# A decoder step on one core: the paged rows of the samples compressed in 32 units of eight pages, 18 of them inside the prompt's attention

## Chip, core and metric

The kernel runs on one core of a Trainium2 chip. The metric is the device time of one launch in microseconds (us), lower is better. The core has a matrix engine (TensorE, PE), a vector engine (VectorE, DVE), a scalar engine (ScalarE, ACT), a general engine (GpSimd, POOL) and a queue that mostly issues transfers (SyncE, SP). Matmuls write into PSUM, which has eight banks here: one bank is 128 partitions x 512 fp32. SBUF is the on-chip memory of the other operands.

## What is computed

One layer of a decoder with two groups of heads, for a prompt of 512 tokens and for eight samples that decode eight tokens each behind 4096 stored ones. The change touches one part, the compression of a sample's stored rows (`compress`). A sample's past lies in 32 pages of 128 rows, chosen by a page table. 16 consecutive rows make a segment; each compressed key and value comes from two neighbouring segments by a first layer (64 hidden units for keys, 64 for values), a SiLU and a second layer:

```python
def compress(rows, pe, w1, w2, k_norm):
    ...
    w1r = w1.reshape(2, 2, CMP_STRIDE, A_DH, CMP_HID)
    per = jnp.einsum('bnjcgd,cxjdh->bnxcgh', seg, w1r)
    bias = jnp.einsum('cxjd,cxjdh->ch', pe.reshape(2, 2, CMP_STRIDE, A_DH), w1r)
    hid = per[:, :-1, 0] + per[:, 1:, 1] + bias[:, None, :]
    out = jnp.einsum('bncgh,chd->bncgd', jax.nn.silu(hid), w2)
    return rms_norm(out[:, :, 0], k_norm), out[:, :, 1]
```

`per[..., 0]` is what a segment gives as the first of a pair, `per[..., 1]` as the second, so the sum takes the second part shifted by one segment. With the compressed keys a sample's queries choose 16 blocks of the past, attend to these, to the compressed rows and to a window of 512 rows (`nsa_combine`); the prompt does the same with its own rows. The stored rows don't depend on anything that the step computes.

## The kernel before

The stages run one after the other: `project_in` (to about 760 us), `mlstm_heads` (to 951), `compress_prompt` (955 to 985), `attend_prompt` (985 to 1204), `attend_samples` (1207 to 1739), `project_out` (1742 to the end). Each writes one list of instructions per engine by hand; what an engine does next is fixed, and the engines meet at semaphores.

*Prompt's attention* (`attend_prompt`, L1180). The loop runs over 64 "duos" d: a pair of heads f (eight of them), selected or window keys y (two), and a tile of 128 queries qt (four). For each, PE computes `scores(d + 2)` (L1242 and the causal mask L1245) two duos ahead, turns the probabilities of duo d (L1257, `turned`), and every four duos multiplies with the values (L1268, L1273, `values`). DVE takes the maximum (L1368), inverts the sums and scales (L1377); ACT exponentiates (L1329) and then copies the turned probabilities of the duo before from PSUM (L1314, `copied`). The scores have four PSUM banks, the turned probabilities two, the output two. SP loads the gates of a pair of heads (`az_scratch`), stores its result (`cat_scratch`), and issues four pages of sample 0 for each pair of heads (L1220), 32 pages into the buffer `wide`.

*Samples* (`attend_samples`, L1402). The hidden sums of a sample are 32 steps (`hidden`, L1515): two halves of 16 pages x two halves of a row's columns x eight weight blocks; a step is one fp32 matmul 128x128 by 128x512, which the trace shows as two records. Two PSUM banks take them in turn. After each eight steps ACT splits the bank (`split`, L1692 and L1693): the first part of the pair goes to `first`, the second to `second`. DVE adds both and the bias (`hidden_sum`, L1769), ACT makes the sigmoid in three passes (L1701 to L1705), DVE multiplies (`hidden_gated`, L1775), and PE applies the second layer (`second_layer`, L1526); ACT copies keys and values out, DVE normalizes the keys (L1831), PE turns them (`keys_turned`, L1534).

Sample 0 does its 32 steps ahead of everything. From then on the hidden sums of sample b + 1 stand among the work of sample b:

```python
            for i in range(4):
                hidden(0, i, range(8))
            ...
                window_scores(b)
                hidden(c, 0, range(8))
                ...
                second_layer(b)
                hidden(c, 1, range(8))
                keys_turned(b)
                hidden(c, 2, range(0, 2))
                compressed_scores(b)
```

with c = b + 1. The rest of `hidden(c, 2)` and `hidden(c, 3)` stands among the compressed scores, the window and the nine parts of the selected scores (`scores(b, j)`, L1600). The last sample has none.

A sample's selected keys and values are 32 more page loads into `s_kv`, which exists once. SP issues its quarters 0 and 2 and all pages that are compressed; ACT issues quarters 1 and 3 (`load_kv`, which calls `load_pages`, L1908: eight loads of a page number into a register, then eight transfers), quarter 3 right behind the first exponentials of a cycle, once the sample before is through with its values.

Of the kernel before, what the change touches and what calls it, by code (L numbers as in the profile page):

```python
# [50 lines left out]
NGATE = 2 * MH + 3 * AH  # L51

# [1028 lines left out]

def compress_prompt(nc, B, a):

    NC = NCMP_P
    with Semaphores(nc) as sem, ExitStack() as ctx:
# [8 lines left out]
        pbias, ph, pk, pv, pt = ps("cp_pbias", [P, 1]), ps("cp_ph", [P, 2, CH]), ps("cp_pk", [32, KV * AD]), ps("cp_pv", [P, KV * AD]), ps("cp_pt", [P, 2, 32])  # L1094
        loaded, biased, hid_done, split, summed_up, exp_done, hid_ready = (sem(n) for n in (
# [5 lines left out]
        @block.sync  # L1101
        def _(sp):
            sp.dma_start(B.cw1[:], a["cmp_w1"]).then_inc(loaded, 16)
            sp.dma_start(cpe[:], a["cmp_pe"]).then_inc(loaded, 16)
            sp.wait_ge(loaded, 32)

        @block.tensor
        def _(pe):
# [7 lines left out]
            for c in range(2):  # L1116
                for k in range(8):
                    last = nc.tensor.matmul(ph[:, c, 0:P], B.cw1[:, c, k, :], B.cmpin[:, :, k * 64 + c * 32:k * 64 + c * 32 + 32],
                                            start=k == 0, stop=k == 7)
                last.then_inc(hid_done, 1)  # L1120
            pe.wait_ge(hid_ready, 1)
# [7 lines left out]
            last.then_inc(kv_done, 1)  # L1129
            pe.wait_ge(k_ready, 1)  # L1130
# [5 lines left out]
        def _(act):  # L1136
# [11 lines left out]
            s_.activation(gate[:], hid[:], ACT.Exp, bias=B.hbias_neg[:, 0:1], scale=-1.0).then_inc(exp_done, 1)  # L1148
            act.wait_ge(ms_ready, 1)
# [3 lines left out]
            s_.activation(B.kcT[:, :, 0:NC], pt[:, :, 0:NC], ACT.Copy)  # L1153

        @block.vector
        def _(dve):
# [20 lines left out]
            v.tensor_tensor(kn, kn, B.knw[0:NC, 0:AD].unsqueeze(1).to_broadcast([NC, KV, AD]), ALU.mult).then_inc(k_ready, 1)  # L1177


def attend_prompt(nc, B, a, o):  # L1180
# [5 lines left out]
    ND = len(duos)  # L1186
    with Semaphores(nc) as sem, ExitStack() as ctx:
# [6 lines left out]
        az, cat = sb("a_siluz", [P, 4, TP]), sb("a_cat", [P, 2, TP])  # L1194
        pS, pT, pO = ps("a_pS", [P, 2, 2, CH]), ps("a_pT2", [P, 2, CH]), ps("a_pO", [P, 2, CH])
        az_in, stored = [sem(f"a_az_in{i}") for i in range(4)], [sem("a_stored0"), sem("a_stored1")]
# [9 lines left out]
        @block.sync  # L1206
        def _(sp):
            def gate(f):
                if f >= 4:
                    sp.wait_ge(out_ready, f - 3)  # L1210
                sp.dma_start(az[:, f % 4, :], B.az_dram[f, :, 0:TP]).then_inc(az_in[f % 4], 16)

            for f in range(4):
                gate(f)
            for f in range(NF):
                first = f * (NPG // NF)
                numbers = [sp.value_load(B.ptab[0:1, first + i:first + i + 1], min_val=0, max_val=a["pages"].shape[0] - 1)
                           for i in range(NPG // NF)]
                for i, page in enumerate(numbers):
                    sp.dma_start(B.comp[:, first + i, :],  # L1220
                                 a["pages"][bass.ds(page, 1), :, 0:CH].rearrange("x p c -> p (x c)")).then_inc(B.comp0_in, 16)
                sp.wait_ge(out_ready, f + 1)
                sp.dma_start(B.cat_dram[8 + f, :, 0:TP], cat[:, f % 2, :]).then_inc(stored[f % 2], 16)
                if f + 4 < NF:
                    gate(f + 4)
            for i in range(2):
                sp.wait_ge(stored[i], 16 * NF // 2)

        @block.tensor
        def _(pe):  # L1230
# [29 lines left out]
            def values(k):  # L1260
                f, y = k // 2, k % 2
                vt = (B.vsel, B.vwin)[y]
                if y == 0:
                    if f >= 2:
                        pe.wait_ge(out_ready, f - 1)
                    for g2 in range(2):
                        g, j = head(f, g2)
                        mm(pO[64 * g2:64 * g2 + 64, f % 2, :], B.vblk[:, g, j, :], pcT[:, g, :], start=True, stop=False)  # L1268
                pe.wait_ge(t_copied, 4 * k + 4)
                for i in range(4):  # L1270
                    for g2 in range(2):
                        g, j = head(f, g2)
                        last = mm(pO[64 * g2:64 * g2 + 64, f % 2, i * P:TP], vt[:, i, g * AD:(g + 1) * AD],  # L1273
# [14 lines left out]
            for g in range(KV):  # L1288
                pe.wait_ge(c_prob, g + 1)
# [15 lines left out]
        def _(act):  # L1305
# [14 lines left out]
            for g in range(KV):  # L1320
                act.wait_ge(ct_done, g + 1)
                s_.activation(pcT[:, g, :], pT[:, g % 2, :], ACT.Copy).then_inc(ct_ready, 1)
            for d in range(ND):
# [7 lines left out]
                if d >= 1:  # L1331
                    copied(d - 1)
            copied(ND - 1)

        @block.vector
        def _(dve):
# [42 lines left out]
            def output(f):  # L1379
                dve.wait_ge(o_done, 2 * f + 2)  # L1380
                dve.wait_ge(az_in[f % 4], 16 * (f // 4 + 1))
                if f >= 2:
                    dve.wait_ge(stored[f % 2], 16 * (f // 2))
                v.tensor_tensor(cat[:, f % 2, :], pO[:, f % 2, :], az[:, f % 4, :], ALU.mult).then_inc(out_ready, 1)
# [7 lines left out]
            for d in range(ND):  # L1392
# [4 lines left out]
                if d % 8 == 2 and d >= 8:  # L1397
                    output(d // 8 - 1)
            output(NF - 1)


def attend_samples(nc, B, a, o):  # L1402

    NC, NQ, QP, HP = NCMP_S, PAST // CH, NPG // 4, NPG // 2
    NH, PARTS = KV * NC, NQ + 1
    with Semaphores(nc) as sem, ExitStack() as ctx:
        sb = lambda n, s, d=F32: ctx.enter_context(nc.sbuf_tensor(n, s, d))
        ps = lambda n, s: ctx.enter_context(nc.psum_tensor(n, s, F32))
        comp, kvp = B.comp, sb("s_kv", [P, NPG, CH])
        wnd, cw1, cw2 = sb("s_wnd", [P, 2 * 2 * WIN]), sb("cw1_sample", [P, 2, 8, P]), sb("s_cw2", [P, P])  # L1410
        SC = sb("s_scores", [P, PAST + TSA])
        first, second = sb("s_first", [P, KV * PAST // SEG]), sb("s_second", [P, KV * PAST // SEG])
# [17 lines left out]
        gate = second[:, 0:NH]  # L1430
        half = lambda gp: slice(64 * gp, 64 * gp + 64)
        pS, pT, pO, pH = (ps(n, [P, 2, CH]) for n in ("s_pS", "s_pT", "s_pO", "s_pH"))
        kv_in, comp_in = [sem(f"s_kv_in{i}") for i in range(4)], [sem(f"s_comp_in{i}") for i in range(2)]
        cw1_in, az_in, wnd_in, stored = sem("s_cw1_in"), sem("s_az_in"), sem("s_wnd_in"), sem("s_stored")
# [9 lines left out]
        h_done, h_split, hid_sum, sig_ready, hid_ready, kv_done, kc_copied, ms_ready, rstd_ready, kcn_ready, kt_done, kcT_ready = (  # L1444
            sem(n) for n in ("s_h", "s_hsplit", "s_hsum", "s_sig", "s_hid", "s_kvd", "s_kcc", "s_ms", "s_rstd", "s_kcnr", "s_kt", "s_kcTr"))
# [8 lines left out]
        def _(sp):  # L1454
            kept = {}

            def numbers(c, i):
                return sp.value_load(B.ptab[0:1, c * NPG + i:c * NPG + i + 1], min_val=0, max_val=a["pages"].shape[0] - 1)

            def compression(c, part):  # L1460
                for i in range(part * HP, (part + 1) * HP):
                    page = numbers(c, i)
                    if i // QP in (0, 2):
                        kept[c, i] = page
                    sp.dma_start(comp[:, i, :], a["pages"][bass.ds(page, 1), :, 0:CH].rearrange("x p c -> p (x c)")).then_inc(comp_in[part], 16)

            def keys_values(b, q):
                for i in range(q * QP, (q + 1) * QP):
                    page = kept.pop((b, i)) if b else numbers(b, i)
                    sp.dma_start(kvp[:, i, :], a["pages"][bass.ds(page, 1), :, CH:2 * CH].rearrange("x p c -> p (x c)")).then_inc(kv_in[q], 16)  # L1470

            sp.dma_start(cw1[:], a["cmp_w1"]).then_inc(cw1_in, 16)
# [796 lines left out]
```

## Time and profile before

| | |
|---|---|
| time, median of 3 runs (lowest to highest) | 2225.0 us (2224.63 to 2225.61) |
| span of the profiled execution | 2219.7 us |
| PE busy, share of the span | 2029.5 us, 91% |
| PE's weight loads, busy | 1639.7 us, 74% |
| DVE busy | 837.3 us, 38% |
| ACT busy | 697.2 us, 31% |
| POOL busy | 50.5 us, 2% |
| moved by DMA | 315.14 MB, 142 GB/s in the mean |
| page loads for the compression (`wide<-pages`) | 256 of 256.0 KB |
| page loads of selected keys and values (`s_kv<-pages`) | 256 of 256.0 KB, half from SP, half from ACT |

The profile is of one execution of the kernel on its core. A matmul row gives how often it ran or how many rows were merged (x), its tile (rows of the weights * columns of the weights, then rows x columns of what streams through), and in brackets how long the engine had stood before and what released it. Busy time of PE covers what its records span; weight loads are a row of their own (PEld) and can lie under a running matmul. The granted clock (PEclk) is a share of 2.4 GHz: 0.5 is the lower of the two levels, 1.2 GHz.

### The profile page before, as it was taken

The page shows a single profiled execution, that of the slowest core. Times are in us where ns is not written, and L with a number is a line of the kernel's source. Part 1 is how long each engine was busy: PE and PEld are TensorE (multiplying, and loading weights), DVE is VectorE, ACT ScalarE, POOL GpSimd, SP SyncE. Part 2 cuts the span into 40 slices and gives each one's busy share as a digit, 9 for nine tenths or more (in the row PEclk, how much of TensorE's full clock was granted, in tenths as well). Part 3 has the DMA queues.
Part 4 walks back from the last instruction along what each step waited for, and adds up shares of the span by engine and source line. Part 5 has one row for each costly group of instructions (what it writes and reads, how often), then busy time and mean ns, then how long its engine had stood idle before and what let it go on. Part 6 is the DMA issues. An engine that isn't in the chain of part 4 may idle for free. (4 is left out here: it accounts for less than half of the span.)

```text
span 2219.7 us, 36405 instructions
## 1 busy us (share of the span) xinstructions
PE 2029.5 (91%) x14465; PEld 1639.7 (74%) x14465; DVE 837.3 (38%) x1664; ACT 697.2 (31%) x1328; POOL 50.5 (2%) x99
## 2 busy tenths in 40 slices
PE   7999999999999799968997799999996699999998
PEld 7999999999999455655554344444443599989998
DVE  6233235433332344526654134333333422242332
ACT  6332223333332222205663223332232312142222
POOL 0000000000000100000000000000000001100000
PEclk9999999999999788858998999999997899999999
DMA  5552233333331433220113868888974642223220
GB/s 191 163 186 80 86 100 98 107 98 105 106 102 61 157 141 140 82 106 29 58 62 125 268 209 288 293 302 302 313 247 152 227 149 76 81 86 107 93 79 22
DMA packets 163707, 315.14 MB, mean 142 GB/s; under 512 B 18893, under 2 KB 68430, under 8 KB 160466
## 3 DMA queue, kind: packets, MB, share of 16 engines
q1 hardware_dynamic: 143656, 278.98, 37.8%
q10 hardware_dynamic: 19882, 33.83, 4.3%
q8 instruction: 115, 1.88, 0.4%
q14 instruction: 54, 0.44, 0.1%
HBM read 280.75 MB, written 40.26 MB: 145 GB/s over the span
## 5 line engine op out<-in xcount | busy, mean ns | idle before, releaser
L250 PE MATMUL mm<-x_hi,w_hi 128*128 128x288 f32 x1696 | 368.5, 299 | 14.1 <-DVE w_lo L381 14.1
L250 PE MATMUL mm<-x_hi,w_lo 128*128 128x288 f32 x1696 | 363.9, 296 | 0.0
L250 PE MATMUL mm<-x_lo,w_hi 128*128 128x288 f32 x1696 | 363.6, 296 | 0.0
L250 PEld LDWEIGHTS mm<-x_hi,w_hi 128*128 128x128 f32 x1696 | 274.5, 189 | 15.7 <-issue 12.5
L381 DVE TENSOR_TENSOR w_lo<-w_raw,w_hi 128x1024 fp32r<-128x1024 f32 x106 | 129.8, 1225 | 385.3 <-ACT w_hi L280 385.3
L250 PEld LDWEIGHTS mm<-x_hi,w_lo 128*128 128x128 f32 x1696 | 273.8, 189 | 0.0
L250 PEld LDWEIGHTS mm<-x_lo,w_hi 128*128 128x128 f32 x1696 | 273.8, 189 | 0.0
L1515 PE MATMUL s_pH<-wide,cw_sample 128*128 128x512 f32 x512 | 244.5, 619 | 16.1 <-DMA wide<-pages 13.4
L2002 PE MATMUL o_mm<-o_feat_hi,o_w_hi 128*128 128x288 f32 x1024 | 224.0, 301 | 24.0 <-DVE o_feat_lo L2077 17.8
L2002 PE MATMUL o_mm<-o_feat_lo,o_w_hi 128*128 128x288 f32 x1024 | 220.1, 297 | 0.0
L280 ACT ACTIVATE w_hi<-w_raw 128x1024 fp32r<-128x1024 f32 x106 | 112.0, 1057 | 343.3 <-PE mm L250 343.2
L2002 PE MATMUL o_mm<-o_feat_hi,o_w_lo 128*128 128x288 f32 x1024 | 219.7, 296 | 0.0
L1515 PEld LDWEIGHTS s_pH<-wide,cw_sample 128*128 128x128 f32 x512 | 94.4, 196 | 133.1 <-issue 115.7
L2002 PEld LDWEIGHTS o_mm<-o_feat_hi,o_w_hi 128*128 128x128 f32 x1024 | 167.5, 191 | 26.7 <-issue 23.3
L2002 PEld LDWEIGHTS o_mm<-o_feat_lo,o_w_hi 128*128 128x128 f32 x1024 | 166.6, 191 | 0.0
L2002 PEld LDWEIGHTS o_mm<-o_feat_hi,o_w_lo 128*128 128x128 f32 x1024 | 166.3, 191 | 0.0
L2071 DVE TENSOR_TENSOR o_w_lo<-o_w_raw,o_w_hi 128x2048 fp32r<-128x2048 f32 x32 | 73.4, 2292 | 112.0 <-ACT o_w_hi L2032 112.0
L1754 ACT ACTIVATE s_scores<-s_scores,s_mx 128x512 f32<-128x512 f32 (+1 forms) x72 | 48.3, 671 | 115.7 <-DVE s_mx L1870 115.0
L1329 ACT ACTIVATE a_p<-a_pS,a_nmax 128x128 f32<-128x128 f32 (+3 forms) x128 | 66.2, 524 | 16.8 <-DVE a_nmax L1368 16.8
L2032 ACT ACTIVATE o_w_hi<-o_w_raw 128x2048 fp32r<-128x2048 f32 x32 | 60.8, 1900 | 20.0 <-DMA o_w_raw<-w_out 20.0
L1600 PE MATMUL s_pS<-s_kv,qblk 128*64 128x512 f32 x256 | 65.9, 629 | 1.1 <-DVE s_mx L1865 0.6
L1876 DVE COPY s_probT<-s_pT 128x512 f32<-128x512 f32 x64 | 43.4, 687 | 60.9 <-PE s_pT L1613 60.9
(404 smaller groups left out, 2291.8 us busy)
## 6 DMA issues: line engine op xcount, KB each, us to landing
wide<-pages SPq DMA_DIRECT2D x256, 256.0 KB, 3.6
w_raw<-w_in SPq DMA_DIRECT2D x106, 512.0 KB, 4.0
s_kv<-pages SPq DMA_DIRECT2D x128, 256.0 KB, 10.7
s_kv<-pages ACTq DMA_DIRECT2D x128, 256.0 KB, 8.0
o_w_raw<-w_out SPq DMA_DIRECT2D x16, 1024.0 KB, 8.1
o_w_raw<-ple_gate SPq DMA_DIRECT2D x16, 1024.0 KB, 7.4
m_state<-state SPq DMA_DIRECT2D x4, 2056.0 KB, 12.8
state_sample<-m_state SPq DMA_DIRECT2D x4, 2056.0 KB, 6.6
```

The source lines that it names most:

```text
L250: last = nc.tensor.matmul(mm[:, s % 3, y, 0:HALF], w[:, m % RING, kk, :], f[:, k, y * HALF:(y + 1) * HALF], start=k == 0 and i == 0, stop= ...
L280: s_.activation(whi[:, m % RING], raw[:, m % RING], ACT.Copy).then_inc(whi_done, 1)
L381: v.tensor_tensor(wlo[:, m % RING], raw[:, m % RING], whi[:, m % RING].bitcast(F32), ALU.subtract).then_inc(wlo_done, 1)
L1329: s_.activation(prob[:, d % 2, g2, 0:(qt + 1) * P], pS[:, d % 2, g2, 0:(qt + 1) * P], ACT.Exp, bias=nmx[:, d, g2:g2 + 1], accum_out=rs[:, ...
L1515: last = mm(pH[:, x, :], cw1[:, x, k, :], comp[:, HP * cc:HP * cc + HP, k * 64 + x * 32:k * 64 + x * 32 + 32], start=k == 0, stop=k == 7)
L1600: last = mm(pS[half(gp), j % 2, :], B.qblk[:, gp, b, :], kvp[:, 4 * j:4 * j + 4, gp * P:(gp + 1) * P], start=True, stop=True)
L1754: s_.activation(chunk(j), chunk(j), ACT.Exp, bias=mx[:, 11:12], accum_out=rs[:, j:j + 1]).then_inc(p_ready, 1)
L1876: last = v.tensor_copy(probT[:, j % 2], pT[:, j % 2, :].rearrange("p (n r) -> p n r", r=P))
L2002: last = nc.tensor.matmul(mm[:, j % 2, x, 0:HALF], w[:, j % 2, k, :], f[:, k, cols], start=k == 0 and i == 0, stop=k == KD - 1 and i == 2)
L2032: s_.activation(whi[:, j % 2], raw[:, c % 2, :, (j % 2) * P:(j % 2 + 1) * P], ACT.Copy).then_inc(whi_done, 1)
L2071: v.tensor_tensor(wlo[:, j % 2], raw[:, (j // 2) % 2, :, (j % 2) * P:(j % 2 + 1) * P], whi[:, j % 2].bitcast(F32), ALU.subtract).then_inc( ...
```

## The change

The samples' hidden sums become one stream of 32 units (`NU`), eight pages each (`UP`), four units to a sample. A unit has 16 steps of 256 columns (`UC`) in place of 512, two "half units" of eight steps. Four new functions do the loading, a step, the evacuation and the sum of any unit:

```diff
+UP = 8
+UC = UP * PAGE // SEG * KV
+NU = NB * NPG // UP
+UNITS_EARLY = 18
...
+def load_unit(sp, B, a, u):
+    if u >= 2:
+        sp.wait_ge(B.h_done, 2 * (u - 1))
+    numbers = [sp.value_load(...) for i in range(UP)]
+    for i, page in enumerate(numbers):
+        sp.dma_start(B.comp[:, (u % 2) * UP + i, :], ...).then_inc(B.comp_in[u % 2], 16)
...
+def hidden_step(nc, pe, B, pH, step):
+    half_unit, k = divmod(step, 8)
+    u, x = divmod(half_unit, 2)
+    if k == 0:
+        if x == 0:
+            pe.wait_ge(B.comp_in[u % 2], 16 * UP * (u // 2 + 1))
+        if half_unit >= len(pH):
+            pe.wait_ge(B.h_split, half_unit + 1 - len(pH))
+    slot = (u % 2) * UP
+    last = nc.tensor.matmul(pH[half_unit % len(pH)][:], B.cw1[:, x, k, :], B.comp[:, slot:slot + UP, k * 64 + x * 32:k * 64 + x * 32 + 32],
+                            start=k == 0, stop=k == 7)
+    if k == 7:
+        last.then_inc(B.h_done, 1)
...
+def hidden_split(nc, act, B, pH, half_unit):
+    ...
+    act.wait_ge(B.h_done, half_unit + 1)
+    if u >= 2:
+        act.wait_ge(B.h_sum, u - 1)
+    nc.scalar.activation(B.hid[rows, c, q * UC:(q + 1) * UC], pH[half_unit % len(pH)][0:64, :], ACT.Copy)
+    nc.scalar.activation(B.htmp[rows, u % 2, :], pH[half_unit % len(pH)][64:128, :], ACT.Copy).then_inc(B.h_split, 1)
...
+def hidden_added(nc, dve, B, u):
+    ...
+    nc.vector.tensor_tensor(x, x, B.htmp[:, u % 2, lost:UC], ALU.add).then_inc(B.h_sum, 1)
```

The sums of all samples stay in SBUF (`B.hid`, a part of `wide`); the page buffer `B.comp` shrinks from 32 pages to two units. The first-layer weights `cw1` are loaded once, in `compress_prompt`, and kept; before, `attend_samples` loaded them again. Where the 32 units run:

- Unit 0 in `compress_prompt` (two banks), half of its steps before the second layer, half before the keys are turned.
- Unit 1 in `attend_prompt` ahead of the loop, four steps in front of each of the four turns of compressed probabilities.
- Units 2 to 17 in the loop, four steps (`STEPS`) for each duo; in this stage the hidden sums have one bank, taken from the output, and `values` waits for the store of the pair of heads before (`out_ready, f`).
- Units 18 to 31 in `attend_samples`: samples 0 to 6 do two units each, sample 7 none. They keep the places that `hidden` had.

In `attend_prompt`:

```diff
-            for f in range(4):
+        @block.sync
+        def _(sp):
+            for u in range(2, UNITS_EARLY + 2):
+                load_unit(sp, B, a, u)
+        @block.gpsimd
+        def _(pool):
...
                 if d + 2 < ND:
                     scores(d + 2)
+                for k in range(STEPS):
+                    hidden_step(nc, pe, B, pH, 32 + STEPS * d + k)
                 turned(d)
...
                 if d >= 1:
                     copied(d - 1)
+                if d >= 2 and d % 2 == 0:
+                    hidden_split(nc, act, B, pH, 4 + d // 2 - 1)
```

The gates' loads and the results' stores of the prompt go from SP's queue to POOL's (three gate buffers instead of four). In `attend_samples` the 32 steps of sample 0 at the start and the wait for its weights go; `hidden(b, i)` now names the i-th half unit of the two that belong to cycle b; ACT no longer splits sample 0 ahead of the first sigmoid; `hidden_sum` becomes two sums of one unit (`added`); the bias moves into the sigmoid's first pass and into `hidden_gated`. SP loads a unit, the next window, another unit, then quarters 0 and 2 of the selected pages.

In the following rows of the two orders a row is one kind of matmul or activation (result <- operands, columns, how many in a row). `a_pS` are scores, `a_pT` turned probabilities, `a_pO` the output, `a_pH` and `s_pH` hidden sums; `wide` holds the pages and the kept sums, `cw` the first-layer weights; line numbers of the changed program are its own.

TensorE in the prompt's loop, three duos, before:

```order
L1242 MATMUL a_pS<-ksel,landing 128x512 x2
L1245 MATMUL a_pS<-causal,ident 128x128 x2
L1257 MATMUL a_pT<-ident,a_p 128x128 x4
L1242 MATMUL a_pS<-kwin,landing 128x128 x2
L1245 MATMUL a_pS<-causal,ident 128x128 x2
L1257 MATMUL a_pT<-ident,a_p 128x128 x6
```

and with the change:

```order
L1307 MATMUL a_pS<-ksel,landing 128x512 x2
L1310 MATMUL a_pS<-causal,ident 128x128 x2
L1108 MATMUL a_pH<-wide,cw 128x256 x4
L1322 MATMUL a_pT<-ident,a_p 128x128 x4
L1307 MATMUL a_pS<-kwin,landing 128x128 x2
L1310 MATMUL a_pS<-causal,ident 128x128 x2
L1108 MATMUL a_pH<-wide,cw 128x256 x4
L1322 MATMUL a_pT<-ident,a_p 128x128 x6
```

Four hidden steps now stand between the scores of the duo after next and the turn of the current one, in every duo.

ScalarE in the same loop, with the change (before, only the exponentials and the copies stand there, at lines 1329 and 1314):

```order
L1400 ACTIVATE a_p,a_rowsum<-a_pS,a_nmax 128x384 x2
L1383 ACTIVATE a_pT<-a_pT 128x2x2x128
L1122 ACTIVATE wide<-a_pH 64x256
L1123 ACTIVATE hid_second<-a_pH 64x256
L1400 ACTIVATE a_p,a_rowsum<-a_pS,a_nmax 128x512 x2
L1383 ACTIVATE a_pT<-a_pT 128x2x3x128
L1400 ACTIVATE a_p,a_rowsum<-a_pS,a_nmax 128x128 x2
```

At every second duo two evacuations of a half unit follow the copy of the turned probabilities.

TensorE at the start of the samples, before:

```order
L1643 MATMUL s_pO<-s_mine,s_scores 128x8 x3
L1515 MATMUL s_pH<-wide,cw_sample 128x512 x32
L1543 MATMUL s_pS<-s_wnd,qblk 64x512 x2
L1545 MATMUL s_pO<-kwin_new,qblk 64x64 x2
L1515 MATMUL s_pH<-wide,cw_sample 128x512 x8
L1526 MATMUL s_pT<-s_cw,s_hidg 128x128 x4
```

and with the change:

```order
L1690 MATMUL s_pO<-s_mine,s_scores 128x8 x3
L1590 MATMUL s_pS<-s_wnd,qblk 64x512 x2
L1592 MATMUL s_pO<-kwin_new,qblk 64x64 x2
L1108 MATMUL s_pH<-wide,cw 128x256 x8
L1573 MATMUL s_pT<-s_cw,s_hidg 128x128 x4
```

The 32 steps of sample 0 are gone from the front, and the eight that follow the window's scores have half the columns.

## Rows read from the trace of the kernel before

**Rows 1.** The page, busy tenths of PE in 40 slices of the span.

```profile
PE   7999999999999799968997799999996699999998
```

**Rows 2.** Table by stage: stretch, its us, busy PE, PEld, DVE, ACT, POOL, PEclk, DMA share, GB/s.

```profile
1014.00:1199.00 185.00, 172.22 (x1088) 103.31 (x1088) 107.96 (x262) 111.55 (x317) 0.00 (x0) 0.98 0.18 56
1443.00:1504.00 61.00, 56.78 (x502) 28.80 (x490) 24.09 (x68) 19.33 (x46) 0.00 (x0) 0.97 0.85 294
1686.00:1740.00 54.00, 34.65 (x420) 19.63 (x416) 22.58 (x70) 11.33 (x35) 0.00 (x0) 0.75 0.31 107
```

**Rows 3.** Waits of PE from 1014 to 1199 us: total us, times, longest.

```profile
PE a_pT L1257 <- DVE a_p L1377: 11.6, 17, 1.7
PE a_pS L1242 <- ACT a_p L1329: 1.4, 1, 1.4
```

**Rows 4.** Timeline of the prompt's loop: start us, us, engine, line, operation, tile, [idle before].

```profile
1041.30 1.13 PE L1242 MATMUL a_pS<-ksel,landing 64*128 64x512 f32 x4
...
1054.80 0.60 PE L1257 MATMUL a_pT<-ident,a_p 128*128 128x128 f32 x4
...
1055.43 0.60 ACT L1314 ACTIVATE a_pT<-a_pT 128x512 f32<-128x512 f32 x1 [2.75 <-PE a_pT L1257]
...
1055.75 0.71 PE L1245 MATMUL a_pS<-causal,ident 128*128 128x128 f32 x4
...
1064.22 1.13 PE L1242 MATMUL a_pS<-ksel,landing 64*128 64x512 f32 x4
```

**Rows 5.** ACT's evacuations: timeline of compress_prompt, and L1692 (ns shortest/median/longest, stretch).

```profile
970.85 0.27 ACT L1145 ACTIVATE cp_first<-cp_ph 64x128 f32<-64x128 f32 x1 [3.54 <-PE cp_ph L1118]
...
L1692 ACT ACTIVATE s_first<-s_pH x32: 589/591/591, 1222.2 to 1670.4; 64x512 f32<-64x512 f32 x32
```

**Rows 6.** Timeline of PE and its weight loads among the hidden steps of a cycle.

```profile
1446.80 4.88 PE L1515 MATMUL s_pH<-wide,cw_sample 128*128 128x512 f32 x11
...
1447.23 0.19 PEld L1515 LDWEIGHTS s_pH<-wide,cw_sample 128*128 128x128 f32 x1 [0.24 <-issue]
```

**Rows 7.** Timeline of PE, window scores of two successive samples.

```profile
1443.42 1.08 PE L1543 MATMUL s_pS<-s_wnd,qblk 128*64 128x512 f32 x4
...
1504.05 1.08 PE L1543 MATMUL s_pS<-s_wnd,qblk 128*64 128x512 f32 x4
```

**Rows 8.** Timeline of one sample's cycle, from ACT's page loads to the selected scores.

```profile
1450.93 3.88 ACTq L1908 DMA_DIRECT2D s_kv<-pages  x8
...
1454.86 0.59 ACT L1692 ACTIVATE s_first<-s_pH 64x512 f32<-64x512 f32 x1 [7.52 <-issue]
...
1458.79 0.69 DVE L1831 TENSOR_TENSOR s_kcn<-s_kcn,s_kcms 128x512 f32<-128x512 f32 x1 [0.61 <-ACT s_kcms L1732]
...
1460.84 0.60 PE L1534 MATMUL s_pS<-ident,s_kcn 128*128 128x128 f32 x4
...
1474.74 1.94 PE L1600 MATMUL s_pS<-s_kv,qblk 128*64 128x512 f32 x8
```

**Rows 9.** Timeline of PE at the samples' start; last, the line of the selected scores.

```profile
1212.51 30.28 PE L1515 MATMUL s_pH<-wide,cw_sample 128*128 128x512 f32 x64 [2.69 <-DMA cw_sample<-cmp_w]
...
1249.62 9.89 PE L1515 MATMUL s_pH<-wide,cw_sample 128*128 128x512 f32 x16 [5.71 <-DMA wide<-pages]
...
1276.29 3.78 PE L1515 MATMUL s_pH<-wide,cw_sample 128*128 128x512 f32 x4 [7.68 <-DMA wide<-pages]
...
L1600 PE MATMUL s_pS<-s_kv,qblk x256: 592/592/1114, 1292.8 to 1723.8; 128*64 128x512 f32 x128
```

**Rows 10.** Timeline of ACT: a pass of the sigmoid, and the window's exponentials.

```profile
1493.44 1.05 ACT L1701 ACTIVATE s_second<-s_first 128x1020 f32<-128x1020 f32 x1 [1.95 <-DVE s_first L1769]
...
1688.85 0.69 ACT L1716 ACTIVATE s_scores<-s_pS,s_mx 128x512 f32<-128x512 f32 x1 [7.42 <-DVE s_mx L1823]
```

**Rows 11.** Timeline of PE in the prompt's compression: second layer and the turned keys.

```profile
976.30 0.74 PE L1123 MATMUL cp_pk<-cw,cp_hidg 64*31 64x64 f32 x5 [3.16 <-DVE cp_hidg L1166]
...
983.68 0.42 PE L1132 MATMUL cp_pt<-ident,cp_kf 31*128 31x31 f32 x2 [4.59 <-DVE cp_kf L1177]
```

More of the change, by code:

```diff
@@ L1079, in _ @@
                     weighted_keys(h + 1)
+def load_unit(sp, B, a, u):
+    if u >= 2:
+        sp.wait_ge(B.h_done, 2 * (u - 1))
+    numbers = [sp.value_load(B.ptab[0:1, u * UP + i:u * UP + i + 1], min_val=0, max_val=a["pages"].shape[0] - 1) for i in range(UP)]
+    for i, page in enumerate(numbers):
+        sp.dma_start(B.comp[:, (u % 2) * UP + i, :], a["pages"][bass.ds(page, 1), :, 0:CH].rearrange("x p c -> p (x c)")).then_inc(
+            B.comp_in[u % 2], 16)
+def hidden_step(nc, pe, B, pH, step):
[12 more added lines that the diff above has]
+def hidden_split(nc, act, B, pH, half_unit):
+    u, x = divmod(half_unit, 2)
+    c, q = divmod(u, NPG // UP)
+    rows = slice(64 * x, 64 * x + 64)
+    act.wait_ge(B.h_done, half_unit + 1)
[4 more added lines that the diff above has]
+def hidden_added(nc, dve, B, u):
+    c, q = divmod(u, NPG // UP)
+    lost = 0 if q else KV
+    dve.wait_ge(B.h_split, 2 * u + 2)
+    x = B.hid[:, c, q * UC - KV + lost:(q + 1) * UC - KV]
+    nc.vector.tensor_tensor(x, x, B.htmp[:, u % 2, lost:UC], ALU.add).then_inc(B.h_sum, 1)
 def compress_prompt(nc, B, a):
@@ L1120, in _ @@
                 last.then_inc(hid_done, 1)
+            for k in range(8):
+                hidden_step(nc, pe, B, pH, k)
             pe.wait_ge(hid_ready, 1)
@@ L1129, in _ @@
             last.then_inc(kv_done, 1)
+            for k in range(8, 16):
+                hidden_step(nc, pe, B, pH, k)
             pe.wait_ge(k_ready, 1)
@@ L1288, in _ @@
             for g in range(KV):
+                for k in range(4):
+                    hidden_step(nc, pe, B, pH, 16 + 4 * g + k)
                 pe.wait_ge(c_prob, g + 1)
@@ L1454, in _ @@
         def _(sp):
[L1455 to L1472, printed above, removed]
             sp.dma_start(wnd[:], a["win_pages"][0]).then_inc(wnd_in, 16)
-            keys_values(0, 0)
+            load_kv(sp, 0, 0)
             sp.dma_start(az[:], B.az_dram[:, :, TP:T].rearrange("f p t -> p f t")).then_inc(az_in, 16)
-            sp.wait_ge(h_done, 2)
-            compression(1, 0)
-            keys_values(0, 2)
-            sp.wait_ge(h_done, 4)
-            compression(1, 1)
+            load_kv(sp, 0, 2)
             for b in range(NB):
-                if b + 2 < NB:
-                    sp.wait_ge(h_done, 4 * (b + 1) + 2)
-                    compression(b + 2, 0)
+                u = UNITS_EARLY + 2 + 2 * b
+                if u < NU:
+                    load_unit(sp, B, a, u)
                 if b + 1 < NB:
@@ L1672, in _ @@
                     if j in (2, 4, 6):
[L1673 to L1674 removed]
+                        hidden(b, 3, range(1 + j // 2, 2 + j // 2))
+                hidden(b, 3, range(5, 8))
                 for j in range(PARTS + 1):
@@ L1707, in _ @@
             load_kv(act, 0, 1)
-            for i in range(4):
-                split(0, i)
             for part in range(3):
```

174 lines of the change are left out of this document (84 added, 90 removed).

## The prediction

> **What bounds the kernel now.** I read the busy digits first: TensorE (PE) is busy nine tenths nearly everywhere, the samples' stage included [rows 1]. The table by stage says the same in numbers: in the prompt's attention PE is busy 172.2 of 185 us at a granted clock of 0.98, in one sample's cycle 56.8 of 61 us, and only the last sample, which has no hidden-layer work beside it, is loose: 34.7 of 54 us, clock 0.75 [rows 2]. Third I read what PE waited for in the loop of the prompt: 11.6 us for VectorE (DVE) and 1.4 us for ScalarE (ACT), 13.0 us in 185 [rows 3]. So the loop into which 16 of the 18 units go (the first two run ahead of it) is a PE loop with 7% of air. Last I read the timelines around each wait.
>
> One "duo" is a pair of heads against one tile of queries; 64 run in the loop. From the scores with 512 columns at 1041.30 to the same place eight duos later at 1064.22 the loop takes 22.92 us, 2.87 us per duo [rows 4].
>
> **The change, part by part.** *Price of a step.* A step of 512 columns is two records; eleven records began within 4.9 us, 0.428 us apart [rows 6]. A step of 256 columns has the same two records at half the columns: 0.214 us each, 0.428 us a step. In all 512 steps of 0.428 take the place of 256 of 0.856 us: nothing is saved on PE, 18 x 16 x 0.428 = 123 us only change place. This supposes that a weight load still hides: it takes 0.19 us under a record of 0.428 us [rows 6] and would have 0.214 us to hide under, so I take it as hidden. The Trainium skill ("TensorE: Matmul & The Clock Gate", "What overlaps and what doesn't") says that a weight load overlaps with running matmuls only where the row groups differ, and here all are full; by it, half-size steps would pay for their loads. The trace disagrees: full-height loads lie wholly under the records here. It is a rival below, by rows.
>
> *Prompt's loop.* 64 duos get four steps each, 1.71 us, between scores and turning: 109 us. PE's 13.0 us of waits can be filled with them [rows 3]: 96 us. Then a new wait. The hidden sums have one PSUM bank in this stage, so the steps at every even duo wait until ACT has emptied the half unit before, and ACT does that after copying the probabilities turned last. By the rows: turning starts at 1054.80, ACT's copy runs from 1055.43 for 0.60 us, to 1056.03 [rows 4]; then two evacuations of 64x256, between 0.27 us at 64x128 and 0.59 us at 64x512 [rows 5], so 0.38 us each by the line between, to 1056.8; the hand-over to PE costs at least its first weight load, 0.19 us [rows 6], some 0.25 us as an estimate: 1057.05. PE itself is through with the next scores and their mask, started at 1055.75, by 1056.25. So it stands 0.8 us, at 32 even duos: 25 us. The other kind of even duo has a longer copy and longer scores and comes to the same. Loop: 109 - 13 + 25 = **+121 us**; ends +96 (no such wait) and +126 (nothing of the 13 filled beyond 8).
>
> *Ahead of the loop.* In the prompt's compression eight steps stand between the first layer and the second, where PE waited 3.16 us, and eight where it waited 4.59 us [rows 11]. PE ran at half clock there, so the first eight may take 6.8 us and push by 3.7; the second eight fit or nearly; one more evacuation and a sum end the stage: +4 us, ends 0 and +9. The next 16 steps stand among the turns of the compressed probabilities, 6.8 us at full clock and 13.7 at half, against some 5 us of waits there; a warmer clock pays part back: +3 us, ends -3 and +9. Gates and results of the prompt go through the POOL queue in place of SP; each has several duos of slack, only the last store is awaited: +1 us, ends 0 and 3. The page loads on SP have some 18 us for each unit of eight (four duos of 4.6 us), against 7.5 us of issue [rows 8] and a landing: no wait. *Prompt together:* +121 + 4 + 3 + 1 = **+129 us**.
>
> *Start of the samples.* The 64 records of sample 0 go (30.3 us), and with them a wait for the weights of 2.69 us and page waits of 5.71 and 7.68 us [rows 9]. What is late next is ACT: it blocks 7.5 us for each load of eight pages (registers and issue) [rows 8], twice here, with three sigmoid passes of 1.05 us [rows 10] between: from about 1208, where the stage begins, to 1226; then 1.1 us of exponentials (0.69 [rows 10] and a short one), 0.8 us of evacuation and 3.4 us to the turned keys: 1231.4. From there to the selected scores it now takes 13.9 us (1460.84 to 1474.74 [rows 8]); halved steps take 3.7 off, a cold clock adds 2.5 (next part): 1244.1 against 1292.8 now [rows 9], 48.7 us earlier. With the rest of that cycle (3.5, next part): **-52 us**.
>
> *Samples 1 to 6.* A cycle is 60.63 us [rows 7], of which the steps are 27.4 us; half, 13.7 us, goes. From the window's scores (1443.42) PE comes to the turned keys at +17.42 now, and 16 halved steps earlier, at +10.6. But the keys are not there: ACT blocks for 7.52 us on its page loads, evacuates at 1454.86, copies the keys, and DVE's last operation on them runs from 1458.79 for 0.69 us [rows 8], +16.1 now and +15.65 with a shorter evacuation. So PE stands 5 us, and of 6.85 us only 1.8 are gained. After that: 10 steps before the scores give 3.7 (of 4.3; the chain through ACT and DVE keeps the rest), three single steps among the scores 1.3: 6.8 us by their end. In the value stage ACT no longer waits 1.95 us for the summed sample [rows 10] and evacuates 0.4 us less; most of it shows: 2.2. That is 9.0 us. The 5 us of standing cost clock: after waits of 5.71 and 7.68 us, 16 records took 9.89 us and four 3.78 us, where 0.428 each would be 6.85 and 1.71 [rows 9]; 3.0 and 2.1 us lost. I take 2.5, so 6.5 us a sample, six times: **-39 us**; ends -54 (no clock lost) and -33. Sample 7 had no steps and keeps its time. Page traffic per cycle falls by a quarter; nothing new waits for it.
>
> *Sum.* +129 - 52 - 39 = **+38 us**. The profiled execution has a span of 2219.7 us, 5.3 us under the median of the runs, 2225.0; what lies around the span is unchanged, so the median becomes **2263 us**.
>
> **Rivals.** *A, the steps hide in the prompt's loop (faster).* Place: between scores and turning. If PE's records there are mostly latency (short loads of 64 rows, switches between kinds of matmul) that other matmuls can fill, the loop grows by far less than 96. It decides in favour of the change once the loop grows by less than 83 us (then +83 + 8 is met by -91). Price: if 50 us of the loop are such gaps and ACT's evacuation is never late, +109 - 13 - 50 + 8 = +54, against -52 - 54: 2173 us. For it: 7% of waits are only those that a semaphore shows. Against: 172 of 185 us busy.
> *B, a draw.* No wait for the single bank and no lost clock: +96 + 8 - 52 - 54 = -2: 2223 us. For it: ACT has 73 us free in the loop. Against: the order that ACT follows puts the copy first.
> *C, half-size steps don't hide their weight loads.* 0.19 us more on 512 records of the loop alone (64 x 8): +97 us, some 2360. Against: the rows above.
> That the change doesn't do what it says is excluded: the printed order shows the steps in the prompt's loop.
>
> **How the numbers follow.** Forecast (PE-bound loop, ACT-bound samples) 0.74; A 0.12; B 0.11; C 0.03. A measurement of this kernel tells about 0.2% (4.5 us) from nothing. Faster: A and a third of B, 0.15; same: the rest of B, 0.08; slower: 0.77. The forecast's own range, from the ends of its terms, is 2236 to 2282. Taking B in, the range is 2223 to 2282; A and C stay out.
>
> **What would show it.** Right: the prompt's loop near 306 us instead of 185, PE waiting some 0.8 us at every second group of steps, released by ACT's evacuation; a cycle of a sample near 54 us with PE idle about 5 us ahead of the turned keys, released by DVE, and a lower clock behind it; the first selected scores some 49 us sooner after the stage's start. Wrong: a loop under 275 us, cycles under 51 us or over 58, or weight loads standing between the records of the half-size steps.

## The result, and the profile after

The changed kernel takes 2248.05 us (median of 4 runs, 2245.82 to 2252.32) beside 2225.15 us for the kernel before on the same chip (2224.63 to 2225.61): a ratio of 1.0111 with a 95% interval of 1.0096 to 1.0125, slower by 23 us. The profiled execution has a span of 2244.0 us, 24.3 us above that of the kernel before, and the stages account for it like this (a piece ends where the next begins; starts of the lines named, from the views by line and the timelines):

| piece | before, us | after, us | moved | forecast |
|---|---|---|---|---|
| to the first layer of the prompt's compression | 967.0 | 969.8 | +2.8 | 0 |
| from there to the first scores | 31.8 | 31.8 | 0 | +4 |
| from there to the loop's first turn | 17.9 | 22.5 | +4.6 | +3 |
| loop, to its last values | 186.4 | 294.2 | **+107.8** | +121 |
| to sample 0's first selected scores | 89.7 | 46.7 | **-43.0** | +1 - 48.5 |
| to sample 7's window scores | 393.2 | 343.0 | **-50.2** | -3.5 - 39 |
| to the end | 533.7 | 536.0 | +2.3 | 0 |
| sum | 2219.7 | 2244.0 | +24.3 | +38 |

The page's two rows for PE, after: the digits of the prompt's attention stay at nine and spread over more slices, those of the samples fall from nine to seven and eight [rows 1]:

```profile
PE   7999999999998899879999977788886699999998
...
PEclk9999999999999788769999989999997899999999
```

The table by stage says by how much: the loop, one sample's cycle, the last sample (columns as in [rows 2]).

```profile
1024.00:1318.50 294.50, 280.26 (x1602) 196.55 (x1600) 110.73 (x272) 134.42 (x376) 6.46 (x12) 1.00 0.39 126
1495.30:1548.20 52.90, 43.53 (x478) 28.18 (x474) 23.55 (x68) 17.51 (x46) 0.00 (x0) 0.97 0.74 261
1708.00:1765.00 57.00, 34.06 (x420) 19.54 (x416) 22.58 (x70) 11.33 (x35) 0.00 (x0) 0.75 0.36 129
```

The loop is as full as it was (280 of 294.5 us, clock 1.00). The cycle is shorter by 7.7 us and now idle for 9.4 of 52.9. What PE waited for in the loop has changed completely [rows 3]:

```profile
PE a_pH L1108 <- ACT hid_second L1123: 13.1, 31, 1.3
PE a_pO L1338 <- ACT a_pT L1383: 1.1, 1, 1.1
```

The waits for VectorE are gone, filled by the steps; 31 waits for ScalarE's evacuation of the one bank stand in their place. One of them in the timeline:

```profile
1100.53 1.60 PEld L1108 LDWEIGHTS a_pH<-wide,cw 128*128 128x128 f32 x8
1100.64 1.89 PE L1108 MATMUL a_pH<-wide,cw 128*128 128x256 f32 x8
...
1102.37 0.60 PE L1322 MATMUL a_pT<-ident,a_p 128*128 128x128 f32 x4
...
1103.01 0.60 ACT L1383 ACTIVATE a_pT<-a_pT 128x512 f32<-128x512 f32 x1 [4.66 <-PE a_pT L1322]
...
1103.32 0.71 PE L1310 MATMUL a_pS<-causal,ident 128*128 128x128 f32 x4
...
1103.50 0.36 ACT L1122 ACTIVATE wide<-a_pH 64x256 f32<-64x256 f32 x1
...
1103.88 0.38 ACT L1123 ACTIVATE hid_second<-a_pH 64x256 f32<-64x256 f32 x1
...
1104.31 1.99 PE L1108 MATMUL a_pH<-wide,cw 128*128 128x256 f32 x8 [0.28 <-ACT hid_second L1123]
...
1106.14 0.82 PE L1322 MATMUL a_pT<-ident,a_p 128*128 128x128 f32 x6
```

Four steps begin at 1100.64 and the turn behind them at 1102.37: 1.73 us, 0.43 us a step, with all eight weight loads (1.60 us) lying under the records. ScalarE copies at 1103.01, evacuates at 1103.50 and 1103.88, and only at 1104.31 does PE go on: the order that the prediction described.

One cycle of a sample, after [rows 8]:

```profile
1495.27 1.08 PE L1590 MATMUL s_pS<-s_wnd,qblk 128*64 128x512 f32 x4
...
1502.52 4.93 ACTq L1943 DMA_DIRECT2D s_kv<-pages  x8
...
1507.55 0.38 ACT L1122 ACTIVATE wide<-s_pH 64x256 f32<-64x256 f32 x1 [8.36 <-issue]
...
1511.05 0.69 DVE L1866 TENSOR_TENSOR s_kcn<-s_kcn,s_kcms 128x512 f32<-128x512 f32 x1 [0.61 <-ACT s_kcms L1769]
...
1511.80 1.11 PE L1581 MATMUL s_pS<-ident,s_kcn 128*128 128x128 f32 x4 [5.78 <-DVE s_kcn L1866]
...
1523.37 3.16 PE L1647 MATMUL s_pS<-s_kv,qblk 128*64 128x512 f32 x12
...
1548.23 1.08 PE L1590 MATMUL s_pS<-s_wnd,qblk 128*64 128x512 f32 x4
```

ScalarE is blocked for 8.36 us by its page loads, the keys are turned 16.5 us into the cycle (17.4 before), and PE stands 5.78 us ahead of them. This cycle has the longest block: in the mean of samples 1 to 6 the block is 7.7 us (7.6 before), the keys are turned at 16.0 us, PE stands 5.3 us and a cycle is 53.0 us (60.7 before). The turn itself takes 1.11 us where 0.60 us stood before. The table by stage for the stretch of the wait and the two behind it:

```profile
1505.00:1511.00 6.00, 1.01 (x5) 0.56 (x3) 1.38 (x2) 2.46 (x8) 0.00 (x0) 1.00 1.05 386
1511.00:1515.00 4.00, 3.20 (x12) 2.18 (x12) 1.08 (x4) 1.46 (x4) 0.00 (x0) 0.57 1.05 387
1515.00:1523.00 8.00, 7.70 (x57) 5.14 (x53) 3.53 (x16) 2.42 (x8) 0.00 (x0) 1.00 1.01 372
```

PE was busy for 1.0 of 6 us; behind that the granted clock is 0.57 for 4 us, mostly the lower level, and then full again.

The start of the samples, after [rows 9]:

```profile
1318.81 3.99 SPq L1094 DMA_DIRECT2D wide<-pages  x8
...
1319.62 0.54 POOL L1288 DMA_DIRECT2D cat_scratch<-a_cat  x1 [28.88 <-DVE a_cat L1458]
...
1326.11 0.34 SPq L1533 DMA_DIRECT2D s_wnd<-win_pages  x1
...
1342.11 3.94 ACTq L1943 DMA_DIRECT2D s_kv<-pages  x8
...
1346.48 0.23 DVE L1855 CUSTOM_DVE_ANT_0 s_pO<-s_pO,newmask 128x64 f32<-128x64 f32 x1 [5.71 <-DMA s_az<-az_scratch]
...
1365.03 1.94 PE L1647 MATMUL s_pS<-s_kv,qblk 128*64 128x512 f32 x8
```

The stage opens once the prompt's last store, now from POOL, has landed: 6.5 us after its issue (3.0 before). SP issues the eight pages of unit 19 beside that store. Then two things end at nearly the same time: ScalarE's second block of loads (1342.11 + 3.94 = 1346.05) and VectorE's wait for the samples' gate (1346.48).

### The profile page after: what moved, and what is told of

Its sections match the earlier page's. It is cut to its first block and busy times, and to the rows that moved or that the text cites. A ratio compares the mean times of both kernels' runs of the same rounds, so it can differ in the third digit from the quotient of the medians.

```text
span 2244.0 us, 37928 instructions
## 1 busy us (share of the span) xinstructions
PE 2033.9 (91%) x14977; PEld 1734.7 (77%) x14977; DVE 839.1 (37%) x1688; ACT 706.6 (31%) x1392; POOL 59.4 (3%) x115
## 5 line engine op out<-in xcount | busy, mean ns | idle before, releaser
L256 PE MATMUL mm<-x_hi,w_hi 128*128 128x288 f32 x1696 | 368.9, 299 | 14.2 <-DVE w_lo L387 14.2
L1108 PE MATMUL a_pH<-wide,cw 128*128 128x256 f32 x544 | 132.8, 387 | 14.5 <-ACT hid_second L1123 14.5
L1108 PE MATMUL s_pH<-wide,cw 128*128 128x256 f32 x448 | 124.3, 419 | 0.0
L1108 PEld LDWEIGHTS a_pH<-wide,cw 128*128 128x128 f32 x544 | 98.9, 192 | 31.1 <-ACT hid_second L1123 10.2
L1108 PEld LDWEIGHTS s_pH<-wide,cw 128*128 128x128 f32 x448 | 86.8, 207 | 35.8 <-issue 24.7
L1383 ACT ACTIVATE a_pT<-a_pT 128x256 f32<-128x256 f32 (+1 forms) x64 | 45.1, 705 | 158.2 <-PE a_pT L1322 158.2
L1442 DVE TENSOR_REDUCE a_nmax<-a_pS 128x2 f32<-128x256 f32 (+1 forms) x64 | 51.8, 809 | 41.3 <-PE a_pS L1310 41.3
```

What stands on the lines that cost most here:

```text
L256: last = nc.tensor.matmul(mm[:, s % 3, y, 0:HALF], w[:, m % RING, kk, :], f[:, k, y * HALF:(y + 1) * HALF], start=k == 0 and i == 0, stop= ...
L1108: last = nc.tensor.matmul(pH[half_unit % len(pH)][:], B.cw1[:, x, k, :], B.comp[:, slot:slot + UP, k * 64 + x * 32:k * 64 + x * 32 + 32], ...
L1383: s_.activation(probT[:, k % 2, :, 0:qt + 1, qt * P:(qt + 1) * P], pT[:, :, 0:(qt + 1) * P].rearrange("p x (t q) -> p x t q", q=P), ACT.Co ...
L1442: v.tensor_reduce(nmx[:, d, :], pS[:, d % 2, :, 0:(qt + 1) * P], AX, ALU.max, negate=True).then_inc(max_ready, 1)
```

## The experiments

All ratios are to the kernel before on the same chip. Unless said otherwise an edit is made to the changed kernel, whose own ratio is 1.0111.

### Evacuate first: where the wait for the bank comes from

```diff
+                if d >= 2 and d % 2 == 0:
+                    hidden_split(nc, act, B, pH, 4 + d // 2 - 1)
                 if d >= 1:
                     copied(d - 1)
-                if d >= 2 and d % 2 == 0:
-                    hidden_split(nc, act, B, pH, 4 + d // 2 - 1)
```

> Changed kernel with one edit: in the prompt's loop ScalarE evacuates a finished half unit before it copies the turned probabilities, not after. If the 13.1 us that TensorE waits for the single bank come from that order, the wait falls to under 2 us, the loop from 294 to some 282 us and the time from 2248 to some 2236 us. If the copy that now comes later holds the next turn instead, or another wait of equal length lies behind, the loop falls by less than 4 us and the time stays at 2245 us or more.

2227.93 us, ratio 1.0028 (1.0017 to 1.0039): 18 us of the 23 come back from the order of two instructions, and the time is 8 us below the first forecast. The wait in the loop, then the loop from the first turn to the last values in the table by stage: this run, the changed kernel, the kernel before.

```profile
PE a_pH L1108 <- ACT hid_second L1123: 0.4, 1, 0.4
```

```profile
1022.10:1296.00 273.90, 272.36 (x1599) 194.18 (x1599) 110.63 (x272) 132.70 (x376) 6.46 (x12) 1.00 0.41 135
```

```profile
1024.10:1318.30 294.20, 279.96 (x1599) 196.44 (x1599) 110.63 (x272) 134.42 (x376) 6.46 (x12) 1.00 0.39 126
```

```profile
1016.70:1203.10 186.40, 173.65 (x1095) 103.40 (x1095) 106.53 (x257) 110.51 (x312) 0.00 (x0) 0.98 0.17 56
```

The loop takes 273.9 us in place of 294.2, 20.3 us less, where the list of waits had shown 13.1: a wait of 0.42 us cost 0.65. What the list shows is a lower bound here. TensorE's idle time fell by 12.7 us (14.2 to 1.5), and its busy time by another 7.6 (280.0 to 272.4) with the same number of records. The place shown above, in this run:

```profile
1096.11 0.71 PE L1310 MATMUL a_pS<-causal,ident 128*128 128x128 f32 x4
...
1096.66 1.89 PE L1108 MATMUL a_pH<-wide,cw 128*128 128x256 f32 x8
...
1098.39 0.82 PE L1322 MATMUL a_pT<-ident,a_p 128*128 128x128 f32 x6
```

Without the wait the steps begin 0.55 us behind the mask's first record, with it 0.99 us (1103.32 to 1104.31). Of these 0.44 us the list shows 0.28; the rest lies under the mask's last record. From the first step to the turn it then takes 1.73 us without the wait and 1.83 us behind it (1104.31 to 1106.14).

The late copy held nothing up: the one wait for a copy is 1.1 us, as in the changed kernel. That the wait came from the order on ScalarE is shown. A second bank was not tried: PSUM has none left in this stage, and two halves of one bank would have PE write one while ScalarE reads the other. The Trainium skill ("PSUM — Partial Sum Buffer", "PSUM bank collisions raise a hardware error") says that two engines may not use one bank of the same partitions at once; no run here shows it.

### Quarter 3 of the pages from SP: what makes the keys late

```diff
                     sp.wait_ge(pv_done, PARTS * b + 6)
                     load_kv(sp, b + 1, 2)
+                    sp.wait_ge(pv_done, PARTS * (b + 1))
+                    load_kv(sp, b + 1, 3)
...
-                if b:
-                    act.wait_ge(pv_done, PARTS * b)
-                    load_kv(act, b, 3)
```

> Changed kernel with one edit: from the second sample on, quarter 3 of the selected pages is issued by SP (behind quarter 2) and not by ScalarE. If ScalarE's block is what keeps the turned keys late, the 5.8 us that TensorE waits ahead of them go in each of the cycles of samples 1 to 6, with some 1 us of lost clock, and about as much in the last: cycles of 46.5 us in place of 53, 2248 - 46 = 2202 us. If the chain through VectorE and ScalarE behind the second layer is what is late, or quarter 3 now lands late for the selected scores, a cycle gains under 3 us and the time stays above 2228 us.

2201.46 us, ratio 0.9909 (0.9896 to 0.9923): 45 us less, as the first theory said. All that PE waits for in a cycle, then the six cycles of samples 1 to 6 in the table by stage, in this run and in the changed kernel:

```profile
PE s_pT L1662 <- ACT s_scores L1790: 1.8, 5, 0.6
PE s_pO L1676 <- DVE s_probT L1910: 1.2, 1, 1.2
PE s_pT L1608 <- DVE s_scores L1874: 0.3, 1, 0.3
```

```profile
1390.35:1672.21 281.86, 256.72 (x2851) 164.51 (x2844) 141.37 (x408) 105.16 (x276) 0.00 (x0) 0.99 0.83 280
```

```profile
1389.91:1707.96 318.05, 264.96 (x2851) 171.21 (x2844) 141.36 (x408) 105.14 (x276) 0.00 (x0) 0.95 0.71 249
```

The wait ahead of the keys is gone, the clock is 0.99 in place of 0.95, and a cycle takes 47.0 us in the mean in place of 53.0. Of these 6.0 us, 4.7 are idle time of PE (53.1 to 25.1 us in six cycles) and 1.4 its busy time (265.0 to 256.7 us for as many records), the most that the lower clock can have cost. The same edit to the kernel before:

> The kernel before with one edit: from the second sample on, quarter 3 of the selected pages is issued by SP and not by ScalarE. If ScalarE's block costs only where TensorE has no hidden steps to lay beside it, the cycles with 32 full steps keep their 60.7 us to within 1 us and only the last sample gains its 7 us: 2223 - 7 to 2223 - 13, some 2213 us. If the block costs the kernel before as much as the changed one, 6.5 us in each of seven cycles go: 2178 us.

2215.88 us, ratio 0.9959 (0.9946 to 0.9973). Its cycles with steps keep their length (60.5 us, from 1321.53 to 1684.71 six of them); the last sample, which has none, gains 7.9 us between its window scores and its last selected ones. So ScalarE's block was there before, under PE's steps. The change took half of the steps away and laid the block bare: it freed 6 us per cycle that it could not collect.

### Fewer units early

```diff
-UNITS_EARLY = 18
+UNITS_EARLY = 11
+UNITS_CYCLE = 3
+UNITS_IN = 3
...
-    STEPS = 4
+    STEPS = 16 * (UNITS_EARLY - 2)
+    starts = [i * ND * 8 // STEPS for i in range(STEPS // 8 + 1)]
```

(`starts` spreads the half units over the duos so that none begins in the duo in which the one before ends.)

> Changed kernel with 11 units early in place of 18, three units in place of two in each of seven cycles, a third page buffer, sums of four samples kept in place of eight. The loop loses 7 units: 7 x 16 x 0.428 = 48 us and 14 waits of 0.42 us, 54 us in all: some 240 us. If the cycles are bound by ScalarE up to the turned keys, the half of each added unit that stands ahead of these is free, and a cycle grows by 3.4 us of 6.85: 2248 - 54 + 24 = 2218 us. If the cycles are bound by TensorE throughout, they grow by 6.85 us: 2242 us or more. If units are cheaper in the loop than in a cycle, the time rises above 2250 us.

2227.54 us, ratio 1.0015 (1.0001 to 1.0028): between the two forecasts. The loop fell by 59.1 us (235.1 in place of 294.2), a little more than the 54 forecast. A cycle grew by 5.8 us (mean of seven), not by 3.4, because the added half unit, which was to fill the wait for the keys, met ScalarE's block in another place. In the samples' stage:

```profile
PE s_pH L1110 <- ACT hid_second L1126: 24.0, 7, 5.0
```

With three half units ahead of the keys and two banks, the third waits until ScalarE, back from its page loads, has emptied the first. The block stays what bounds the cycle; it only moved.

### The start of the samples

```diff
+            sp.dma_start(az[:], B.az_dram[:, :, TP:T].rearrange("f p t -> p f t")).then_inc(az_in, 16)
             load_kv(sp, 0, 0)
-            sp.dma_start(az[:], ...)
             load_kv(sp, 0, 2)
+            load_kv(sp, 0, 3)
...
-            load_kv(act, 0, 3)
...
             def gathered(b):
+                if b == 0:
+                    dve.wait_ge(az_in, 16)
...
-            dve.wait_ge(az_in, 16)
```

> Changed kernel with the start of the samples alone changed: the samples' gate is loaded ahead of the first quarter of selected pages and VectorE waits for it only where it is used, and quarter 3 of sample 0 is issued by SP in place of ScalarE. If these two, which both end 20 us after the stage's start, hold the first window's exponentials, the first selected scores come some 5 us sooner: 2243 us. If something else is late there (the window's rows, the pages), under 2 us are gained.

2239.96 us, ratio 1.0076 (1.0062 to 1.009), 7.8 us less. From the loop's last values to the first selected scores it takes 40.4 us in place of 46.7, and the wait ahead of sample 0's keys, 6.7 us in the changed kernel, shrinks. Part of it comes back as a wait for the window's rows, and which of the two edits did more was not tried:

```profile
PE s_pS L1591 <- DMA s_wnd<-win_pages: 4.0, 1, 4.0
...
PE s_pS L1582 <- DVE s_kcn L1867: 0.9, 1, 0.9
```

### The three edits together, with 18, 11 and 4 units early

> Changed kernel with three edits together: ScalarE evacuates the half unit first, quarter 3 of every sample's selected pages is issued by SP, and the samples' gate is loaded first and awaited late. If the three waits lie in different places, their gains add: 0.8%, 2.0% and 0.4% off a ratio of 1.011 is 0.979, some 2176 us beside 2223. If one hides behind another, the time stays above 2185 us.

2174.91 us, ratio 0.9774 (0.976 to 0.9787). The three gains add, so the three waits lay in different places. With the edits the kernel is faster than the kernel before by 50 us.

> The three edits together with 11 units early and three in each cycle. With ScalarE's block gone a unit should cost its 6.85 us of TensorE in a cycle as in the loop: 7 x 6.85 = 48 us less in the loop and 48 us more in the cycles, the time of the three edits with 18 units to within 6 us. If the cycles still hold a wait that added steps fill, it comes out over 6 us faster; if two banks turned over three times a cycle hold TensorE up again, over 6 us slower.

2177.98 us, ratio 0.979 (0.9777 to 0.9804): the same to within 4 us. The mean of six cycles is 53.9 us against 47.4, 6.5 us for a unit of 6.85. Without ScalarE's block a unit costs the same on either side, and moving it gains nothing.

> The three edits together with four units early, sample 0's own, and four in each cycle; one hidden step in every second duo. The loop's idle time (some 20 us by the growth of the loop) takes the 32 steps (13.7 us), so the loop stays near 188 us, 86 us less than with 16 units; the cycles get two more units, 7 x 13.7 = 96 us: some 10 us slower than the three edits with 18 units. If the steps don't fit into the loop's idle time, 20 us or more slower; if the cycles hold waits that they fill, faster.

2251.26 us, ratio 1.0108 (1.0093 to 1.0123): far off the forecast in the cycles, not in the loop. The loop took 188.7 us, as said. The cycles of samples 1 to 6 took 70.7 us in the mean, where 47.4 + 13.7 = 61 had been expected; what PE waited for in the samples' stage, and SP's issues in one cycle:

```profile
PE s_pH L1110 <- DMA wide<-pages: 54.6, 7, 9.1
```

```profile
1436.77 22.86 SPq L1958 DMA_DIRECT2D s_kv<-pages  x24
...
1464.24 21.42 SPq L1096 DMA_DIRECT2D wide<-pages  x24
```

SP issues in order, 24 pages of quarters 0, 2 and 3 in 22.9 us, and only then 24 of the 32 pages of the next units: PE stood for them in each of seven cycles, up to 9.1 us. The expectation had counted PE's time and not SP's queue.

The three loops in which ScalarE evacuates first show what steps cost there. The steps' PE time is their number by 0.428 us:

| steps in the loop | their PE time, us | loop, us | growth | swallowed |
|---|---|---|---|---|
| 0 (before) | 0 | 186.4 | | |
| 32 | 13.7 | 188.7 | 2.3 | 11.4 |
| 144 | 61.6 | 228.6 | 42.2 | 19.4 |
| 256 | 109.6 | 273.9 | 87.5 | 22.1 |

### The last store, and POOL

The last of the prompt's results is stored by SP, with a semaphore of its own, and unit 19 is loaded in the samples' stage behind quarter 0:

```diff
+            sp.wait_ge(out_ready, NF)
+            sp.dma_start(B.cat_dram[7 + NF, :, 0:TP], cat[:, (NF - 1) % 2, :]).then_inc(last_stored, 16)
+            sp.wait_ge(last_stored, 16)
...
             load_kv(sp, 0, 0)
+            load_unit(sp, B, a, UNITS_EARLY + 1)
```

> The three edits with 18 units, and a fourth: the last of the prompt's eight results is stored by SP and not by POOL, and unit 19 is loaded only in the samples' stage, so that SP is free for it. From the last result to the samples' first transfer it took 3.0 us in the kernel before (SP) and 6.5 us in the changed one (POOL). If the queue makes that difference, 3 to 4 us less than with three edits: some 2171 us. If it is the transfer itself, which then waits in either queue, no change: 2175 us.

2175.72 us, ratio 0.9792 (0.9777 to 0.9808): no change. The next stage does open sooner, and the gain was spent at once (waits of PE at the samples' start, then SP's timeline):

```profile
PE s_pH L1108 <- DMA wide<-pages: 2.8, 1, 2.8
```

```profile
1297.20 0.33 SPq L1278 DMA_DIRECT2D cat_scratch<-a_cat  x1
...
1300.12 0.34 SPq L1539 DMA_DIRECT2D s_wnd<-win_pages  x1
```

2.9 us from the store to the next stage in place of 6.5 (7.4 in the run with three edits), and then 2.8 us of waiting for unit 19, which had been moved to let the store through.

That POOL's queue makes the difference is not shown: the edit took away two things at once, the queue and the eight page loads of unit 19 that SP issued beside the store (1318.81, above). The traces tell them apart in part. Time from issue to landing of the last store in the changed kernel; of one from POOL's queue in the loop with four units early, with no page load beside it; of the last store in this run:

```profile
cat_scratch<-a_cat POOLq DMA_DIRECT2D x1, 256.0 KB, 4.1
```

```profile
cat_scratch<-a_cat POOLq DMA_DIRECT2D x1, 256.0 KB, 2.3
```

```profile
cat_scratch<-a_cat SPq DMA_DIRECT2D x1, 256.0 KB, 2.0
```

Of the 3.6 us between 6.5 and 2.9, the queue alone makes 0.3 and the page loads beside the store, by this comparison, 1.8. The other 1.4 us lie behind the landing: the next stage opens 2.4 us after it in all eight runs in which POOL stores last, and 0.9 to 1.0 us after it in the four in which SP does. Why was not tried, and no run has an SP store beside page loads.

> The four edits and a fifth: quarter 1 of every sample's selected pages goes from ScalarE to POOL, which has nothing to do in this stage. ScalarE's sigmoid of sample 0 then need not wait for eight page loads (some 9 us after the stage's start): the first selected scores come 6 to 9 us sooner, 2163 us. If POOL's loads land too late for the third part of the selected scores, cycles grow by over 2 us each and the time rises above 2175 us.

2180.65 us, ratio 0.9808 (0.9792 to 0.9824): slower than without it. The same unit now comes 6.9 us late, and loads from POOL hold up selected scores in some cycles:

```profile
PE s_pH L1108 <- DMA wide<-pages: 6.9, 1, 6.9
...
PE s_pS L1657 <- DMA s_kv<-pages: 5.0, 4, 2.6
```

Neither edit is worth keeping; the three edits with 18 units are the best version found.

## Why the prediction was right, point by point

The forecast was slower by 38 us; it is slower by 23 (24.3 between the profiles). The mechanisms were the ones named, and several terms were mis-sized. The loop's 13.2 us are nearly the whole miss; the misses of the other six pieces in the table, between -7.7 and +4.5 us, cancel to -0.5, which is luck. The forecast's own range, 2236 to 2282, is also not what its ends add up to: these give 2212 to 2287.

- **Price of a step: right.** Half-size steps begin 0.43 us apart and their weight loads lie under the records. Rival C fell, and with it the rule of the Trainium skill quoted beside it; the trace disagrees with that rule here as it did before.
- **Prompt's loop: mechanism right, both sizes high.** "PE's 13.0 us of waits can be filled" was too little: 22.1 us were swallowed, by the table of the three loops, so the steps cost 87.5 us and not 96. The stall was put at 25 us and cost 20.3, by the run without it; its visible part is only 13.1. Together 107.8 in place of 121, which is most of the miss. Rival A (a loop that grows by under 83 us) fell. Its idea, gaps that no semaphore shows, held for some 11 us, not for 50: of the 22.1 us, 11.2 are idle time of PE that went (12.8 before, 1.5 in the run that evacuates first). Another 5.9 us are shorter records of the other matmuls, by the views by line, at a granted clock of 1.00 where it had been 0.98 [rows 2]. The remaining 5 were not taken apart.
- **Ahead of the loop: right in sum.** +4 and +3 forecast, 0 and +4.6 measured. That "a warmer clock pays part back" is borne out: 0.71 and 0.82 in the two pieces, 0.55 and 0.50 before. A further 2.8 us come ahead of all that the change touches; in the twelve traces that place lies between 966.5 and 969.8 us, so this is scatter between runs. POOL's queue: +1 forecast within 0 to 3, and the last store alone cost 3.5, of which the queue itself is 0.3 by the traces. The page loads that SP issues beside that store were not in the forecast.
- **Start of the samples: mechanism half right.** "What is late next is ACT" was true, and VectorE's wait for the gate, which the prediction did not see, ended 0.4 us later still. From the stage's start the keys were turned after 27.0 us (1326.12 to 1353.07) where the forecast had 24.1, from 1207.3 to 1231.4. With the later store, 43.0 us were gained in place of 47.5.
- **Samples 1 to 6: right, and a little low.** The forecast said 5 us of standing ahead of the keys; it was 5.3 in the mean. It took 2.5 us off for the clock, and the clock cost at most 1.4, by the run with quarter 3 on SP. From the keys to the scores 2.0 us were gained in the mean (13.9 to 11.9) where the forecast had 3.7 - 2.5 = 1.2. A cycle gained 7.7 us in place of 6.5, six of them 46 in place of 39.
- **Rival B, the draw,** needed no stall and no lost clock. The run that evacuates first has no stall and lies at 1.0028, nearly that draw. That meets half of B's condition only: the cycles there still lose clock, and the loop grew by 87.5 us and not by B's 96. The changed kernel met neither half.

## What to carry to other kernels

When work is taken out of a stage, ask which other engine's time it was covering: here a block of page loads that cost nothing under 27 us of matmuls cost 6 us a cycle under 14. Work moved into a full stage costs at most its full time less what is idle there, and a single buffer between two engines adds the consumer's place in its own queue; look at what stands ahead of the evacuation in that queue before looking for a second buffer. Filling idle time pays only up to its size: once both stages were full, moving seven units from one to the other changed nothing.

## What was not expected of the hardware

- The last 256 KB store took 6.5 us from issue to the next stage with POOL and 2.9 to 3.0 us with SP, and little of that is the queue. With no page load beside it a store landed 2.3 us after its issue from POOL in most cases (2.9 at most) and 2.0 us from SP. The Trainium skill ("DMA: Bandwidth & Descriptors", "SWDGE vs HWDGE vs iDMA") says that transfers issued from GpSimd have their descriptors written by software and set up more slowly than those from SP; the trace agrees with the direction, by 0.3 us.
- A wait of TensorE that the list shows as 0.42 us in the mean cost 0.65 us: 31 of them, 13.1 us in the list, took 20.3 us out of the loop when they went.
